# Attention groups in reverse order with tile-wise outputs, four weight buffers in the second merge, and yielding scalings

## The edit

The groups of attention run in the order of dilation 16, 4, 1 in place of 1, 4, 16: the dilation-16 result is copied into `acc`, the other two are added. The accumulator has a token for each head half and tile, and `at_fin` works tile by tile behind the dilation-1 additions, with up to three buffers in place of one. The second merge has four weight buffers in place of two and waits, in its first column block, for each tile's outputs. The four loads of the residual are tied to events of the second merge. In the norms but the first, the scalings of the first three tiles have 900 ns added to their modelled start. The last group of down projections uses four PSUM banks in place of two, and in SwiGLU 2 its last tile, with the final norm and the store, is done in two halves of 256 tokens. The core of the diff:

```diff
@@ schedule
+                        s.extra, self.extra = self.extra, 0.0
...
-                key = self.start_of(s.chunk) + s.bias
+                key = self.start_of(s.chunk) + s.bias + s.extra
@@ norm_stream
-            for tt in range(4):
+            for tt, lo, hi in ((0, 0, 512), (1, 0, 512), (2, 0, 512)) + (((3, 0, 256), (3, 256, 512)) if inplace else ((3, 0, 512),)):
...
+                    P.extra = 900.0 if tag != "0" and tt < 3 else 0.0
                     yield None
                     if inplace and c % 4 == 3:
-                        after(tt, c // 4)
+                        after(tt, c // 4, lo, hi)
@@ ffn_stream
-                db = 4 + cnt["d"] % 2
+                db = dbs[cnt["d"] % len(dbs)]
...
-                            yield from down(grp, m, tt)
+                            yield from down(grp, m, tt, (4, 5))
...
-                    for tt in range(4):
+                    for tt, lo, hi in ((0, 0, 512), (1, 0, 512), (2, 0, 512)) + (((3, 0, 256), (3, 256, 512)) if which else ((3, 0, 512),)):
                         for m in range(8):
-                            yield from down(grp, m, tt)
-                            P.events.add("h%s_%d_%d" % (htag, m, tt))
+                            yield from down(grp, m, tt, (4, 5, 2, 3), lo, hi)
+                            P.events.add("h%s_%d_%d_%d" % (htag, m, tt, lo))
@@ at_load, at_proj, at_units
-            tmp_t, pT_t, acc_t = toks(2), toks(2, 4), toks(2)
+            tmp_t, pT_t, acc_t = toks(2), toks(2, 4), toks(2, 4)
...
-                hp, g = k // 3, k % 3
+                hp, g = k // 3, 2 - k % 3
...
-                    if d == 1:
+                    if d == 16:
                         if hp > 0:
                             yield "fin_%d_%d" % (hp - 1, a)
-                        CP("dve", acc[:, a, j * 512:(j + 1) * 512], banks[pvb][:, :], [bt[pvb]], [acc_t[a]])
+                        dst = acc[:, a, :].rearrange("p (i r) -> p r i", r=16)[:, 4 * j:4 * j + 4, :]
+                        CP("dve", dst, banks[pvb][:, :].rearrange("p (r i) -> p r i", r=4), [bt[pvb]], [acc_t[a]], 1067.0)
+                    elif d == 4:
+                        dst = acc[:, a, j:j + 4 * 511 + 1:4]
+                        TT("dve", dst, dst, banks[pvb][:, :], ALU.add, [bt[pvb], acc_t[a]], [acc_t[a]], 1067.0)
                     else:
...
+                        dst = acc[:, a, j * 512:(j + 1) * 512]
+                        TT("dve", dst, dst, banks[pvb][:, :], ALU.add, [bt[pvb], acc_t[a][j]], [acc_t[a][j]])
+                    yield None
+                    if d == 1:
+                        P.events.add("acc_%d_%d_%d" % (hp, a, j))
@@ at_fin
+            fin_t = toks(3)
...
             for hp in range(4):
-                yield "units_%d" % (3 * hp + 2)
...
-                for a in range(2):
-                    for tt in range(4):
+                for tt in range(4):
+                    for a in range(2):
+                        yield "acc_%d_%d_%d" % (hp, a, tt)
...
+                        f, ft = fin[n % len(fin)], fin_t[n % len(fin)]
...
+                    if hp == 3:
+                        P.events.add("yb_%d" % tt)
@@ merge_part
+            nw = (2, 4)[which]
...
-            load(0)
-            yield None
+            for dm in range(nw - 1):
+                load(dm)
+                yield None
...
-                    if which == 1 and n == 1:
-                        yield "at_done"
+                    if which == 1 and dm == 0:
+                        yield "yb_%d" % tt
...
+                P.events.add("m%d_dm%d" % (which, dm))
@@ wout_load
             for tt in range(4):
+                yield "m1_dm%d" % (2 * tt)
                 DMA("sp", box["hT"][:, tt, :, :].rearrange("p c t -> p (c t)"), hsp_d[tt], P.dsem(), 2097152, reads=[hsp_t[tt]],
```

More of the change, by code:

```diff
@@ L64, in __init__ @@
         self.done = False
+        self.extra = 0.0
 class Prog:
@@ L393, in load_x @@
                 for c in range(8):
-                    P.events.add("h0_%d_%d" % (c, tt))
+                    P.events.add("h0_%d_%d_0" % (c, tt))
         def norm_stream(tag, gcol, inplace, after):
-            for tt in range(4):
+            for tt, lo, hi in ((0, 0, 512), (1, 0, 512), (2, 0, 512)) + (((3, 0, 256), (3, 256, 512)) if inplace else ((3, 0, 512),)):
+                n_ = hi - lo
                 for c in range(8):
-                    yield "h%s_%d_%d" % (tag, c, tt)
+                    yield "h%s_%d_%d_%d" % (tag, c, tt, lo)
@@ L400, in norm_stream @@
                     h_ = box["hT"]
-                    ACT(sq[c % 2][:], h_[:, tt, c, :], AF.Square, [hT_t[c][tt]], [sq_t[c % 2]])
+                    ACT(sq[c % 2][:, 0:n_], h_[:, tt, c, lo:hi], AF.Square, [hT_t[c][tt]], [sq_t[c % 2]], n_)
                     yield None
-                    MM(banks[7][:], ones_bf[:], sq[c % 2][:], c == 0, c == 7, [sq_t[c % 2], ones_t], [bt[7]])
+                    MM(banks[7][:, 0:n_], ones_bf[:], sq[c % 2][:, 0:n_], c == 0, c == 7, [sq_t[c % 2], ones_t], [bt[7]], n_)
@@ L404, in norm_stream @@
                     yield None
-                ACT(lnv[:], banks[7][:], AF.Ln, [bt[7]], [lnv_t], scale=1.0 / D, bias=EPS)
+                ACT(lnv[:, 0:n_], banks[7][:, 0:n_], AF.Ln, [bt[7]], [lnv_t], n_, scale=1.0 / D, bias=EPS)
                 yield None
-                ACT(banks[6][:], lnv[:], AF.Exp, [lnv_t], [bt[6]], scale=-0.5)
+                ACT(banks[6][:, 0:n_], lnv[:, 0:n_], AF.Exp, [lnv_t], [bt[6]], n_, scale=-0.5)
                 yield None
                 for c in range(8):
-                    o_, ot = (h_[:, tt, c, :], hT_t[c][tt]) if inplace else (xnT[:, c, tsl(tt)], xn_t[c][tt])
-                    STT(o_, h_[:, tt, c, :], vecs[:, gcol + c:gcol + c + 1], banks[6][:], ALU.mult, ALU.mult,
-                        [hT_t[c][tt], bt[6], vecs_t], [ot], 745.0)
+                    o_, ot = (h_[:, tt, c, lo:hi], hT_t[c][tt]) if inplace else (xnT[:, c, tsl(tt)], xn_t[c][tt])
+                    STT(o_, h_[:, tt, c, lo:hi], vecs[:, gcol + c:gcol + c + 1], banks[6][:, 0:n_], ALU.mult, ALU.mult,
+                        [hT_t[c][tt], bt[6], vecs_t], [ot], 55.0 + n_ * 1.3)
+                    P.extra = 900.0 if tag != "0" and tt < 3 else 0.0
@@ L425, in spill, with store @@
                 reads=[hT_t[c][tt] for c in range(8)], writes=[hsp_t[tt]])
[L427 to L431, removed]
+        out_ds = [P.dsem() for _ in range(10)]
+        def store(tt, q, lo, hi):
+            DMA("sp", outT_d[tt, :, q * 2048:(q + 1) * 2048].rearrange("p (c t) -> p c t", c=4)[:, :, lo:hi],
+                box["hT"][:, tt, q * 4:(q + 1) * 4, lo:hi],
+                out_ds[tt * 2 + q + (2 if lo else 0)], 2048 * (hi - lo), reads=[hT_t[c][tt] for c in range(q * 4, (q + 1) * 4)])
         ffn_box = {}
@@ L478, in gate_up, with down @@
                 yield None
-            def down(grp, m, tt):
+            def down(grp, m, tt, dbs, lo=0, hi=512):
                 n = len(grp)
-                db = 4 + cnt["d"] % 2
+                db = dbs[cnt["d"] % len(dbs)]
                 cnt["d"] += 1
                 for jj in range(n):
-                    MM(banks[db][:], wd_sb[:, jj, m * 128:(m + 1) * 128], actT[:, jj, tsl(tt)], jj == 0, jj == n - 1,
-                       [wd_t[jj], act_t[jj][tt]], [bt[db]])
+                    MM(banks[db][:, 0:hi - lo], wd_sb[:, jj, m * 128:(m + 1) * 128], actT[:, jj, tt * 512 + lo:tt * 512 + hi], jj == 0, jj == n - 1,
+                       [wd_t[jj], act_t[jj][tt]], [bt[db]], hi - lo)
                 yield None
                 h_ = box["hT"]
-                STT(h_[:, tt, m, :], banks[db][:], 0.5, h_[:, tt, m, :], ALU.mult, ALU.add,
-                    [bt[db], hT_t[m][tt]], [hT_t[m][tt]], 690.0)
+                STT(h_[:, tt, m, lo:hi], banks[db][:, 0:hi - lo], 0.5, h_[:, tt, m, lo:hi], ALU.mult, ALU.add,
+                    [bt[db], hT_t[m][tt]], [hT_t[m][tt]], 30.0 + (hi - lo) * 1.29)
                 yield None
@@ L824, in at_proj @@
             for k in range(12):
-                g = k % 3
+                g = 2 - k % 3
                 b = k % 2
@@ L918, in pv @@
                     yield None
-                    if d == 1:
+                    if d == 16:
                         if hp > 0:
                             yield "fin_%d_%d" % (hp - 1, a)
-                        CP("dve", acc[:, a, j * 512:(j + 1) * 512], banks[pvb][:, :], [bt[pvb]], [acc_t[a]])
-                    else:
[L924 to L930, removed]
+                        dst = acc[:, a, :].rearrange("p (i r) -> p r i", r=16)[:, 4 * j:4 * j + 4, :]
[3 more added lines that the diff above has]
+                        TT("dve", dst, dst, banks[pvb][:, :], ALU.add, [bt[pvb], acc_t[a]], [acc_t[a]], 1067.0)
+                    else:
+                        dst = acc[:, a, j * 512:(j + 1) * 512]
+                        TT("dve", dst, dst, banks[pvb][:, :], ALU.add, [bt[pvb], acc_t[a][j]], [acc_t[a][j]])
                     yield None
```

(59 more changed lines are left out.)

## What the kernel has to compute

```python
D_MODEL, SEQ, BATCH, D_FF, EPS = 1024, 2048, 8, 2816, 1e-6
ATT_GROUPS = ((128, 1), (512, 4), (2048, 16))     # (window, dilation), 8 heads each

h = x + 1/2 * SwiGLU_1(RMSNorm(x))
u = RMSNorm(h)
[hgrn2 cols | attention cols | gate cols] = u @ W_in
y_A = HGRN2(u)      # gated recurrence, 4 heads, chunks of 64
y_B = the three dilated attention groups, summed per position and head slot
      with their softmax denominators as weights
h = h + W_out( sigmoid(g_A) * (y_A @ W_A) + sigmoid(g_B) * (y_B @ W_B) )
h = h + 1/2 * SwiGLU_2(RMSNorm(h))
out = RMSNorm_final(h)
```

## Baseline

| what | before |
|---|---|
| time, median of 3 runs (lowest, highest) | 1865.03 us (1861.93, 2139.74) |
| the profiled execution's own time | 1881.11 us |
| its span (slowest core; fastest core) | 1879.6 us (1850.9) |
| granted TensorE clock, cores 0 to 7 | 0.954 0.954 0.968 0.973 0.966 0.970 0.969 0.969 |
| TensorE busy | 1709.8 us, 91% |
| VectorE, ScalarE, GpSimd busy | 765.1 us, 639.6 us, 160.0 us |
| the chain that ended last, by engine | TensorE 78%, ScalarE 7%, VectorE 6%, issue 5%, DMA 2% |

### Its profile

The page is one execution under the profiler, slowest core; times in us unless marked ns, Lnnn a source line. Parts: engine busy times, 40 slices in busy tenths (PEclk is TensorE's granted clock), DMA queues, the critical chain, the costliest instruction groups (busy, mean ns, idle before and its releaser), DMA issues.

```text
span 1879.6 us, 25437 instructions; the slowest of 8 cores (1850.9 to 1879.6 us)
## 1 busy us (share of the span) xinstructions
PE 1709.8 (91%) x8318; PEld 770.3 (41%) x8484; DVE 765.1 (41%) x1228; ACT 639.6 (34%) x1056; POOL 160.0 (9%) x307
## 2 busy tenths in 40 slices
PE   5999999999888898889989987799989999999986
PEld 1444444443334444434434433243334444444432
DVE  3324124223546676544644546344332331332244
ACT  6210110113335676565574555312331001101132
POOL 2000010100013334100000000000000000010000
PEclk9999999999989999999999998788889999999998
DMA  9320343511230001221221222621005132232012
GB/s 239 51 46 14 60 70 65 79 23 46 90 73 12 7 2 24 40 40 32 37 34 29 51 40 35 196 42 26 1 8 82 29 51 34 35 52 39 12 59 121
DMA packets 27776, 95.16 MB, mean 51 GB/s; under 512 B 3200, under 2 KB 3328, under 8 KB 24832
## 3 DMA queue, kind: packets, MB, share of 16 engines
q0 software_dynamic: 23472, 65.19, 20.8%
q1 hardware_dynamic: 4176, 28.34, 4.2%
HBM read 133.52 MB, written 16.78 MB: 80 GB/s over the span
## 4 chain that ended last, share of the span: by engine, by line
PE 78%; ACT 7%; DVE 6%; issue 5%; DMA 2%; POOL 1%; DVEq 0%; ACTq 0%; POOLq 0%
PE bank L321 77%; ACT s_fin L327 2%; ACT L327 1%; DVE s_xnT L333 1%; DVE s_hT L333 1%; DVE s_yatt L330 1%; DMA s_wm<-wmB 1%; PE bank L324 1%; ACT s_lnv L327 1%; DMA s_hT<-xT 1%; ACT s_T L327 1%; DMA s_watt<-watt 1%; ACT s_sq L327 1%; DVE s_acc L330 1%; DVE s_tmp L330 0%
## 5 line engine op out<-in xcount | busy, mean ns | idle before, releaser
L321 PE MATMUL bank<-s_xnT,s_wgu 128*128 128x512 bf16 x2761 | 620.9, 383 | 9.4 <-DVE s_xnT L333 5.3
L321 PEld LDWEIGHTS bank<-s_xnT,s_wgu 128*128 128x128 bf16 x2816 | 277.1, 99 | 348.4 <-issue 31.9
L321 PE MATMUL bank<-s_actT,s_wd 128*128 128x512 bf16 x1379 | 322.0, 387 | 18.9 <-DVE s_hT L333 17.1
L327 ACT ACTIVATE s_sg<-bank 128x512 f32<-128x512 f32 x176 | 105.1, 597 | 654.7 <-PE bank L321 639.4
L330 DVE TENSOR_TENSOR s_actT<-s_sg,bank 128x512 bf16<-128x512 f32 x176 | 120.9, 688 | 467.1 <-PE bank L321 446.7
L321 PE MATMUL bank<-s_xnT,s_watt 128*128 128x512 bf16 x1113 | 279.2, 385 | 17.9 <-ACT s_kR L327 5.2
L333 DVE SCALAR_TENSOR_TENSOR s_hT<-bank,s_hT 128x512 f32<-128x512 f32 x224 | 154.0, 691 | 235.5 <-PE bank L321 231.1
L321 PEld LDWEIGHTS bank<-s_actT,s_wd 128*128 128x128 bf16 x1408 | 139.2, 99 | 184.8 <-issue 31.5
L321 PEld LDWEIGHTS bank<-s_xnT,s_watt 128*128 128x128 bf16 x1152 | 104.8, 98 | 140.9 <-issue 36.9
L321 PE MATMUL bank<-s_xnT,s_wm 128*128 128x512 bf16 x500 | 138.2, 413 | 22.6 <-ACT s_sA L327 16.0
L327 ACT ACTIVATE s_sq<-s_hT 128x512 bf16<-128x512 f32 x128 | 78.8, 626 | 194.0 <-DVE s_hT L333 176.4
(11 more groups left out here) (85 smaller groups left out, 1161.4 us busy)
## 6 DMA issues: line engine op xcount, KB each, us to landing
s_wgu<-wgu POOLq DMA_DIRECT2D x44, 512.0 KB, 5.1
s_wd<-wd POOLq DMA_DIRECT2D x44, 256.0 KB, 8.7
s_watt<-watt POOLq DMA_DIRECT2D x36, 256.0 KB, 3.8
hsp<-s_hT SPq DMA_DIRECT2D x4, 2048.0 KB, 7.0
s_hT<-hsp SPq DMA_DIRECT2D x4, 2048.0 KB, 18.6
outT<-s_hT SPq DMA_DIRECT2D x8, 1024.0 KB, 4.0
s_hT<-xT POOLq DMA_DIRECT2D x6, 1024.0 KB, 24.4
s_whg<-whg POOLq DMA_DIRECT2D x8, 512.0 KB, 17.8
```

Source lines behind the costliest of these rows:

```text
L321: P.op("pe", lambda h: h.matmul(out, lhsT=lhsT, rhs=rhs, start=start, stop=stop, skip_group_check=skip), reads, writes, mm_ns(n))
L327: P.op("act", lambda h: h.activation(out=out, in_=in_, func=func, **kw), reads, writes, act_ns(n))
```

## Measured

Change in run time: -3.3%.

The changed kernel takes 1803.07 us (median of 4 runs), the kernel before 1864.91 us: ratio 0.967, 95% interval 0.965 to 0.969. The profiled execution took 1803.75 us; its cores span 1792.6 to 1802.2 us. The forecast was 1835 us, 1804 to 1862: the right direction, half the size.

What follows compares the result with a forecast made beforehand. TensorE, busy 91% of the span, bounds the kernel; only its idle time and lowered-clock stretches can go. Seam 18 + accumulators and yielding at the close 8 + halved tile 4 + other norms 4 - reloads 4 = 30 us, so 1835 us; range 1804 to 1862.

Steps and rivals of the forecast that it cites:

- The norms in the middle: At the two later norms other than the closing one, four accumulators and yielding scalings may give 4 us.
- The close: At the kernel's end, four accumulators and yielding scalings remove about 8 us; the halved last tile saves about 4.
- Attention's end and the second merge: Seam between attention and second merge: some 15 us of idle time and a third of 9 us clock cost go, 18 us.
- Table reloads: On ScalarE, where Tanh now alternates with Ln and Exp, reloads of 1.28 us take back 4 us.
- The clock on the slowest core: Behind the attention-merge seam: clock 0.81 on the profiled core, counted as nothing; holding 160 us, about 30 us more.

## Afterwards

### Why the forecast had the direction right and half the size

The main cause of the 62 us is the yielding of the norms' scalings (900 ns added to their modelled start, so that the program's fixed order lets other work go first), some 49 us of them. Taken out of the changed kernel, the time goes from 1803.1 to 1853.1 us; put alone into the kernel before, it goes from 1863.9 to about 1815 us: 12.6 us up to the first attention projection, 21.0 us from the output projection to the last gate and up projection, 14.3 us behind that. Nearly all the rest is the attention and merge part: with it as before, the time is 1815.1 us, 12 us more. The 900 ns changed the order of every engine; whether VectorE's new order or TensorE's is worth more, no run shows.

**The norms in the middle: mis-sized, and this is the step that failed.** The forecast gave the scalings and accumulators "4 at the other two norms", a term for which it read no row. The stages measured 15.1 us (541.5 to 526.4 us up to the first attention projection) and 23.4 us (488.1 to 464.7 us from the output projection on), medians of the cores. What was overlooked is what stood behind the scalings in the engines' fixed orders. At the end of SwiGLU 1 a block of eight scalings, 5.36 us on VectorE, came ahead of additions that empty TensorE's banks, and TensorE waited 3.4 us for them twice. In the output projection it waited for no addition, but, on core 7, 6.2 us for scaled tiles (`s_xnT`), since matmuls that need them stood right behind in its order, and 8.4 us for squares (`s_sq`), most of which stood on ScalarE behind a table reload of 1.28 us, Ln and Exp. The forecast put neither into its sum, though the list of waits had 37.1 us for squares on top. (Some 21 us of these belong to the first norm and stay.) With the yielding both waits of the output projection fall to nothing, and 9 us of busy time go too (108.38 to 99.35 us for about as many matmuls): the granted clock there rises from 0.96 to 1.00, which is about 4 us of it by estimate (108.38 times 0.04), and the rest fits the gaps that went, as a matmul on its own shows 0.38 us and one in a row of 72 0.22 us.

**The close: right sum by luck, wrong parts.** Forecast 8 us by accumulators and yielding and 4 by the halved last tile; measured 10.7 us together. Yielding alone gave 14.3 us (95.5 to 81.2). Halving the last tile cost 3.7 us: with the last tile whole the close is 81.1 us in place of 84.8. The trace shows how: ScalarE starts most of the third tile's squares only when all down projections have ended, after 16.95 us of idle time, and then the norms of the third tile and of two halves follow one another, where the whole tile leaves two norms. The four accumulators gave nothing: with two, the kernel took 1804.0 us, and with four but without the yielding the wait only moved, from the additions to the squares of what was added.

**Attention's end and the second merge: right place, too much.** Forecast 18 us; measured 10.8 us from the last attention output to the output projection, and 0.4 us in attention's end itself, as said ("the attention's end itself moves little"). TensorE's wait of 10.4 us for the outputs is gone, but its waits there for scores and probabilities rose from 2.1 us to 12.7 us (10.0 and 2.7 us on core 7): with dilation 1 last, scores and finishing share VectorE and ScalarE. What was won is that the second merge enters with more work done and runs without a pause: TensorE is busy 78.30 of 78.30 us at a granted clock of 1.00, where it had been busy 82.10 of 89.00 us at 0.94. Of this the four weight buffers are the condition: with two, the stretch is 99.4 us and TensorE waits 19.6 us for one weight.

**Table reloads: the number right, the price not shown.** Forecast 4 us. At attention's end four loads of 1.28 us stand on ScalarE, where one stood before. Two of the four lie on the chain of work that ended last (core 7, 1151.80 and 1160.10 us), yet the stretch as a whole did not get longer (33.8 and 33.4 us), and no run takes the loads apart from the rest. The Trainium skill, "ScalarE: Activation LUTs", What ACT_TABLE_LOAD costs, gives about 1283 ns for the load and about 1380 ns for a drain: the load agrees with 1.28 us, the drain does not show, as the next activation starts 1.30 us after the load's start (1151.80 to 1153.10 us).

**The clock on the slowest core.** The forecast counted nothing for the granted clock of 0.81 that the profiled core had in the second merge, and the timed median of before, 1864.9 us, does lie 16 us below that execution's 1881.1 us; the changed kernel's profiled execution, 1803.75 us, lies at its median.

What stays open: why the stretch from the output projection to the last gate and up projection is 2.4 us shorter with the whole change than with yielding alone (464.7 and 467.1 us; on core 7 TensorE waits there 2.0 us for one product of SwiGLU 2 with yielding alone, 0.2 us with the whole change, and neither four accumulators nor the halved tile is needed for it by itself), and which part of 4 us in the attention stages (611.5 to 607.0 us) is more than the spread between cores (604.9 to 615.0 us).

### What to carry to other kernels

Where engines run a fixed order, look at which block stands between a result and the engine that waits for it, and at what stands right behind that result in the waiting engine's own order: here eight short scalings delayed additions on which the bottleneck depended, in another stage the bottleneck itself was made to wait for them, and letting other work go first lengthened no stage by more than 0.3 us. More buffers for the same order only moved the wait to the next result of the late block. Look for such a pattern in every stage that has it, not only in the one that ends last: here it stood in three, and its waits were split over several rows. Work made ready earlier also asks for its next weight earlier; if a large transfer starts at that moment, buffer ahead of it.

### What the runs showed of the hardware that was not expected

A load of 384 KB took 29.07 us to land beside 8 MB on another queue and behind 1 MB on its own, six times the median of 4.6 us of the six such loads around it. And in the profiled execution of before, cores 0 and 1 ran the merge at a granted clock of 0.81 and 0.80, between the two levels of 1.2 and 2.4 GHz, while cores 2 to 7 had 0.95 to 1.00 in the same 75 us; on core 0 the 0.81 lasted from 1221 to 1382 us, well into the output projection. Core 0 repeated a merge tile of 12 matmuls every 3.15 us, core 7 after the change every 2.59 us (the second three rows):

```profile
1224.60 2.27 PE L321 MATMUL bank<-s_xnT,s_wm 128*128 128x512 bf16 x8
1226.70 1.23 PE L321 MATMUL bank<-s_yatt,s_wm 128*128 128x512 bf16 x4
1227.75 2.27 PE L321 MATMUL bank<-s_xnT,s_wm 128*128 128x512 bf16 x7
...
1175.25 1.89 PE L324 MATMUL bank<-s_xnT,s_wm 128*128 128x512 bf16 x8
1176.98 1.03 PE L324 MATMUL bank<-s_yatt,s_wm 128*128 128x512 bf16 x4
1177.84 1.89 PE L324 MATMUL bank<-s_xnT,s_wm 128*128 128x512 bf16 x8
```

In the profiles of the changed kernel and of its six variants all cores have a granted clock of 1.00 from 1215 to 1340 us, also where TensorE had just waited 19.6 us for a weight, and where attention's end and the second merge were as in the kernel before. What brings the lower clock on was not settled.
